# Sparse-attention prologue: all indexer head pairs first, with a projection product in pieces between them, and GpSimd taking four weight splits

## The edit

All twelve head pairs come before the samples. Between them PE does the four prompt tiles of unit 3 (`BESIDE`) in twelve pieces; its fifth tile stays behind the indexer. The last six head pairs alternate between two pairs of banks, and so do the sample chunks. The split of unit 4 moves into the sample chunks (ACT and DVE). POOL makes `w_lo` of units 5 to 8, which DVE made. The 31 bisection steps are dealt anew, and one round of `find` and `mark` for the longest prompt block moves from the key unit into attention.

```diff
-BITS = {3: (7, 2), 4: (4, 2), 5: (4, 2), 6: (4, 2), 7: (4, 0)}
+BITS = {3: (2, 2), 4: (4, 3), 5: (4, 3), 6: (4, 3), 7: (6, 0)}
-LONG_ROUNDS_P = (1, 2, 4, 5, 7, 8, 9, 10, 12, 13, 14)
+LONG_ROUNDS_P = (1, 2, 4, 5, 7, 8, 9, 10, 11, 12, 13, 14)
+BESIDE = INDEX_AFTER + 1
+GROUPS = ((0, 1), (2, 3), (4,))
-        by_pool = [KI]
+        by_pool = [KI] + list(range(BESIDE + 2, V + 1))
...
+        def pair_bank(n):
+            return 4 if n >= PAIRS // 2 and n % 2 else 2
+        def sample_bank(m, c):
+            return 0 if (3 * m + c) % 2 else 2
...
 # index_pe
-            for n in range(PAIRS_AHEAD):
+            for n in range(PAIRS):
                 head_pair(n)
+                if n < PAIRS - 1:
+                    part_q(n)
+                if n == PAIRS - 2:
+                    part_q(n + 1)
                 if n == 1:
                     turn(INDEX_AFTER, 0)
                     turn(INDEX_AFTER, 1)
-            pe.wait_ge(turned_out, n_turned_out[INDEX_AFTER, 1])
             for m in range(NB // 2):
                 for c, (k0, w) in enumerate(chunks(KEYS)):
                     samples(m, c, k0, w)
                     if m:
                         sel(m - 1, c, k0, w)
-                    if c:
-                        head_pair(PAIRS_AHEAD + 2 * m + c - 1)
...
+            def part_q(n):
+                u = BESIDE
+                ...
+                if n == 0:
+                    lower_part(pe, u)
+                    free(u, 0)
+                t, third = divmod(n, 3)
+                out = psum[:, t // 2, WU * (t % 2):WU * (t % 2) + WU]
+                for k in ((0, 1, 2), (3, 4, 5), (6, 7))[third]:
+                    for i, (x, ww) in enumerate(((a_hi_0, wh), (a_hi_0, wl), (a_lo_0, wh))):
+                        last = pe.matmul(out, x[:, k, P * t:P * t + P], ww[:, k, :],
+                                         start=(k == 0 and i == 0), stop=(k == KC - 1 and i == 2), skip_group_check=True)
+                if third == 2 and t % 2:
+                    last.then_inc(product, 1)
...
 # index_act
-            for i in range(PAIRS_AHEAD):
-                if i == 2:
-                    turn_out(INDEX_AFTER, 0)
-                    turn_out(INDEX_AFTER, 1)
+            for i in range(PAIRS):
                 relu_pair(i)
+                if i in (2, 4):
+                    turn_out(INDEX_AFTER, (i - 2) // 2)
+                if i in (7, PAIRS - 2):
+                    take_q(i // (PAIRS - 2))
...
+                    if (m, c) == (1, 1):
+                        split_hi(BESIDE + 1)
...
 # project, DVE
-                if 1 <= i < V and i + 1 not in by_pool:
+                if 1 <= i < V and i != BESIDE and i + 1 not in by_pool:
                     split_lo(i + 1)
...
                     if i == KU:
                         count_above()
-                        find([3])
-                        mark([3])
...
 # index_dve
+                        if (m, c) == (2, 1):
+                            split_lo(BESIDE + 1)
...
 # POOL
-            for u in by_pool:
+            def split_lo_pool(u):
                 n = (OFFSET[u + 1] - OFFSET[u]) // P
                 pool.wait_ge(w_hi_ready, n_w_hi_ready[u])
                 pool.tensor_tensor(w_lo(u)[:, 0:n], w_raw[u % 2][:, 0:n], f32(w_hi(u)[:, 0:n]), ALU.subtract)\
                     .then_inc(w_lo_pool, 1)
+            split_lo_pool(KI)
...
+            for u in by_pool[1:]:
+                split_lo_pool(u)
```

More of the change, by code:

```diff
@@ L242, in bass_hybrid_step @@
         LAST = {name: BASE[name] + len(ks) - 1 for name, ks in PH}
-        by_pool = [KI]
+        by_pool = [KI] + list(range(BESIDE + 2, V + 1))
         by_proj = [u for u, (name, _, k) in enumerate(UNITS) if k == PC]
-        products_of = [KC if u in by_proj else 2 for u in range(NU)]
+        products_of = [KC if u in by_proj else len(GROUPS) if u == BESIDE else 2 for u in range(NU)]
         by_act = [u for u, (name, _, _) in enumerate(UNITS) if name in ("qkv", "gmlp_v")]
@@ L257, in bass_hybrid_step @@
         product, n_product = sem("product"), counts([(u, j) for u in range(NU) for j in range(products_of[u])])
-        free_act, n_free_act = sem("free_act"), counts([(u, j) for u in by_act for j in range(2)])
+        free_act, n_free_act = sem("free_act"), counts([(u, j) for u in by_act for j in range(products_of[u])])
         free_dve, n_free_dve = sem("free_dve"), counts([(u, j) for u in by_dve for j in range(2)])
@@ L297, in bass_hybrid_step @@
         idx_p = [(j, h) for h0 in (0, 4) for j in (3, 2, 1) for h in range(h0, h0 + 4)]
-        PAIRS_AHEAD = 4
+        PAIRS = len(idx_p) // 2
         idx_p_ready, n_idx_p_ready = sem("idx_p_ready"), counts(range(len(idx_p)))
@@ L515, in _, with index_pe @@
             sp.wait_ge(s_y, 16 * KC)
-        def index_pe(pe, turn):
+        def pair_bank(n):
+            return 4 if n >= PAIRS // 2 and n % 2 else 2
+        def sample_bank(m, c):
+            return 0 if (3 * m + c) % 2 else 2
+        def index_pe(pe, turn, part_q):
             pe.wait_ge(free_act, n_free_act[INDEX_AFTER, 1])
@@ L527, in samples @@
                     pe.wait_ge(kidx_new, n_kidx_new[m])
-                if m or c:
-                    pe.wait_ge(relu_s_act, n_relu_s_act[divmod(3 * m + c - 1, 3)])
-                    pe.wait_ge(relu_s_dve, n_relu_s_dve[divmod(3 * m + c - 1, 3)])
+                if m == 0 and c < 2:
+                    if c:
+                        pe.wait_ge(free_act, n_free_act[BESIDE, 1])
+                    else:
+                        pe.wait_ge(relu_p_ready, n_relu_p_ready[2 * (PAIRS - 2) + 1])
+                else:
+                    pe.wait_ge(relu_s_act, n_relu_s_act[divmod(3 * m + c - 2, 3)])
+                    pe.wait_ge(relu_s_dve, n_relu_s_dve[divmod(3 * m + c - 2, 3)])
                 for r in range(2):
                     rows = slice(DI * r, DI * r + DI)
-                    pe.matmul(psum[:, r, 0:w], qi_two[rows, m, :], kidx_b[m % 2][rows, k0:k0 + w],
+                    pe.matmul(psum[:, sample_bank(m, c) + r, 0:w], qi_two[rows, m, :], kidx_b[m % 2][rows, k0:k0 + w],
                               start=True, stop=True).then_inc(idx_s_ready, 1)
@@ L540, in sel @@
                     pe.wait_ge(w_sel_ready, n_w_sel_ready[0])
+                    pe.wait_ge(relu_p_ready, len(n_relu_p_ready))
                 pe.wait_ge(relu_s_act, n_relu_s_act[m, c])
@@ L550, in head_pair @@
             def head_pair(n):
-                if n:
-                    pe.wait_ge(relu_p_ready, n_relu_p_ready[2 * n - 1])
+                if n == PAIRS // 2:
+                    pe.wait_ge(turned_out, n_turned_out[INDEX_AFTER, 1])
+                before = n - 1 if n <= PAIRS // 2 else n - 2
+                if n and pair_bank(before) == pair_bank(n):
+                    pe.wait_ge(relu_p_ready, n_relu_p_ready[2 * before + 1])
                 for half in range(2):
@@ L556, in head_pair @@
                     rows, w = slice(DI * half, DI * half + DI), P * (j + 1)
-                    pe.matmul(psum[:, 2 + half, 0:w], qiT[rows, h // 2, P * j:P * j + P],
+                    pe.matmul(psum[:, pair_bank(n) + half, 0:w], qiT[rows, h // 2, P * j:P * j + P],
                               kiT[rows, 0:w], start=True, stop=True).then_inc(idx_p_ready, 1)
-            for n in range(PAIRS_AHEAD):
+            for n in range(PAIRS):
                 head_pair(n)
+                if n < PAIRS - 1:
+                    part_q(n)
+                if n == PAIRS - 2:
+                    part_q(n + 1)
                 if n == 1:
@@ L677, in free @@
                 elif u - 1 in by_act:
-                    pe.wait_ge(free_act, n_free_act[u - 1, j])
+                    pe.wait_ge(free_act, n_free_act[u - 1, j + (u - 1 == BESIDE)])
                 elif u >= 1:
@@ L728, in product_a @@
                 for j, tiles in enumerate((range(4), (4,))):
+                    if u == BESIDE and j == 0:
+                        continue
                     free(u, j)
-                    if u == INDEX_AFTER + 1 and j:
-                        pe.wait_ge(relu_p_ready, len(n_relu_p_ready))
                     if ready and j == 0:
@@ L759, in product_a @@
                     extra(u, j)
+            def part_q(n):
+                u = BESIDE
+                wh = w_hi(u)[:, :].rearrange("p (k c) -> p k c", k=KC)
+                wl = w_lo(u)[:, :].rearrange("p (k c) -> p k c", k=KC)
+                if n == 0:
[9 more added lines that the diff above has]
+                    last.then_inc(product, 1)
             def product_ki(u, hi, lo):
@@ L884, in _ @@
                 if i == INDEX_AFTER:
-                    index_pe(pe, turn)
+                    index_pe(pe, turn, part_q)
             attention_pe(pe, open_output)
@@ L908, in _, with index_act @@
                     product_b(FIRST[f"ple{l}"] + 1 + i, up_hi[l], up_lo[l], T // 2, operand(f"ple{l}") if i == 0 else None)
-        def index_act(act, turn_out, take_scores):
```

(48 more changed lines are left out.)

## What the kernel has to compute

```python
z = h @ w_in                      # q 1024 | k 256 | v 256 | qi 512 | ki 64 | wi 8
q = partial_rope(rms_norm(q, q_g), pos)
k = partial_rope(rms_norm(k, k_g), pos)
qi = partial_rope(qi, pos); ki = partial_rope(ki, pos)
# indexer: 8 heads of 64
s = einsum('bqhd,bkd->bqhk', qi, ki) * IDX_DIM ** -0.5
score = einsum('bqhk,bqh->bqk', relu(s), wi * N_IDX_HEADS ** -0.5)
score = where(admissible, score, NEG_INF)
_, idx = top_k(score, k_sel)      # 128 of 512 keys (prompt), 256 of 1040 (samples)
# softmax attention over the chosen keys, then h @ w_out
```

## The kernel as it stood

| what | value |
|---|---|
| time, median of 3 | 1630.68 us (1626.75 to 1632.0) |
| the profiled execution's own time | 1627.68 us |
| its span | 1625.9 us |
| PE busy | 1585.4 us (98%) |
| DVE busy | 926.9 us (57%) |
| ACT busy | 628.5 us (39%) |
| POOL busy | 165.4 us (10%) |
| chain that ended last: PE | 90% |
| chain that ended last: DVE | 5% |
| granted clock, mean | 0.996 |

### Its profile

One profiled execution on the slowest core, in us unless ns is written; L12 is line 12 of the kernel. 1 busy time (PEld: TensorE's weight loads), 2 busy tenths in 40 slices (PEclk: granted clock), 3 DMA queues, 4 the chain that ended last, 5 costly groups with the idle time before them and its releaser, 6 DMA issues.

```text
span 1625.9 us, 25930 instructions
## 1 busy us (share of the span) xinstructions
PE 1585.4 (98%) x11137; PEld 1530.5 (94%) x11146; DVE 926.9 (57%) x1303; ACT 628.5 (39%) x968; POOL 165.4 (10%) x269
## 2 busy tenths in 40 slices
PE   7899899999999999999999999999999999999998
PEld 7479767999999999999999999999999999999998
DVE  5478887536662566346647435546652566256643
ACT  6458556433331333123444442434321333123441
POOL 1000000031110011001112100121100110001200
PEclk9999999999999999999999999999999999999999
DMA  6102572122222122211221212322122122221221
GB/s 224 56 30 76 205 279 83 40 74 78 79 78 78 54 77 79 83 73 65 103 95 59 96 70 77 109 78 73 61 101 78 52 78 78 78 78 59 98 95 49
DMA packets 27427, 141.43 MB, mean 87 GB/s; under 512 B 3392, under 2 KB 7104, under 8 KB 14128
## 3 DMA queue, kind: packets, MB, share of 16 engines
q1 hardware_dynamic: 25520, 131.61, 23.2%
q10 hardware_dynamic: 1024, 5.35, 0.9%
q0 software_dynamic: 768, 2.81, 0.5%
HBM read 134.19 MB, written 5.43 MB: 86 GB/s over the span
## 4 chain that ended last, share of the span: by engine, by line
PE 90%; DVE 5%; ACT 2%; issue 1%; DMA 1%; SPq 0%; POOL 0%; DVEq 0%; ACTq 0%
PE psum L692 74%; PE psum L756 8%; PE psum L796 2%; DVE stat L1331 1%; DVE score_p L1460 1%; DVE best L1454 1%; PE psum L745 1%; PE psum L640 1%; PE psum L610 1%; PE psum L557 1%; PE psum L590 1%; PE psum L872 0%; DMA xT<-in_xT 0%; PE psum L770 0%; DVE v_tok L1592 0%
## 5 line engine op out<-in xcount | busy, mean ns | idle before, releaser
L692 PE MATMUL psum<-a_hi,w_hi 128*128 128x320 f32 (+2 forms) x1440 | 329.7, 310 | 1.9 <-DVE w_lo L1382 1.5
L692 PE MATMUL psum<-a_lo,w_hi 128*128 128x320 f32 (+2 forms) x1440 | 327.9, 309 | 0.0
L692 PE MATMUL psum<-a_hi,w_lo 128*128 128x320 f32 (+2 forms) x1440 | 327.9, 309 | 0.0
L692 PE MATMUL psum<-g_hi,w_hi 128*128 128x320 f32 (+2 forms) x1312 | 299.5, 309 | 0.4
L692 PE MATMUL psum<-g_hi,w_lo 128*128 128x320 f32 (+2 forms) x1312 | 298.6, 309 | 0.0
L692 PE MATMUL psum<-g_lo,w_hi 128*128 128x320 f32 (+2 forms) x1312 | 298.4, 309 | 0.0
L1382 DVE TENSOR_TENSOR w_lo<-w_raw,w_hi 128x2048 fp32r<-128x2048 f32 (+1 forms) x101 | 227.1, 2249 | 117.5 <-ACT w_hi L1053 117.2
L1053 ACT ACTIVATE w_hi<-w_raw 128x2048 fp32r<-128x2048 f32 (+2 forms) x102 | 189.6, 1859 | 174.2 <-PE psum L692 172.1
L692 PEld LDWEIGHTS psum<-a_hi,w_hi 128*128 128x128 f32 x1440 | 250.7, 188 | 3.4 <-DVE w_lo L1382 1.7
L692 PEld LDWEIGHTS psum<-a_lo,w_hi 128*128 128x128 f32 x1440 | 251.2, 188 | 0.0
L692 PEld LDWEIGHTS psum<-a_hi,w_lo 128*128 128x128 f32 x1440 | 251.1, 188 | 0.0
(11 more groups left out here) (223 smaller groups left out, 1813.4 us busy)
## 6 DMA issues: line engine op xcount, KB each, us to landing
w_raw<-in_weights SPq DMA_DIRECT2D x93, 1024.0 KB, 4.8
key_b<-in_keyT SPq DMA_DIRECT2D x8, 1024.0 KB, 10.7
w_raw<-in_weights SPq DMA_DIRECT2D x8, 768.0 KB, 4.1
val_b<-in_val ACTq DMA_DIRECT2D x5, 1024.0 KB, 6.4
val_b<-in_val SPq DMA_DIRECT2D x3, 1024.0 KB, 10.9
xT<-in_xT SPq DMA_DIRECT2D x2, 1280.0 KB, 7.0
out_yT<-xT SPq DMA_DIRECT2D x8, 320.0 KB, 2.2
kidx_b<-in_kidxT SPq DMA_DIRECT2D x8, 256.0 KB, 4.0
```

The lines of the kernel that those rows point to most:

```text
L692: last = pe.matmul(psum[:, 2 * j + bank, 0:t1 - t0], w[:, k, P * j:P * j + P], x[:, k, t0:t1], start=(k == 0 and n == 0), stop=(k == K - 1 ...
```

## A guess before measuring

PE was taken as full from 94.4 us, but not the indexer's limit, since banks refill only after their relu. Terms -6 + 1.5 + 1.3 - 0.3 = -3.5 us gave 1627.0 us, range 1621.5 to 1632.

## On the chip

The edit hardly moved the run time (+0.35%).

| kernel | median us | lowest to highest | executions |
|---|---|---|---|
| before | 1630.33 | 1625.9 to 1633.31 | 19 |
| after | 1635.87 | 1631.39 to 1638.69 | 19 |

After against before the ratio is 1.0035, 95% interval 1.0027 to 1.0043: the change costs 5.5 us, where the forecast of 1627.0 us was a gain of 3.3. The profiled execution after took 1637.05 us (span 1635.3), 1.2 us more than its median; that of before took 2.7 us less than its own. So the two traces stand 9.4 us apart, and the medians 5.5.

The account below looks back on a forecast made before the run.

Parts of the forecast that it names:

- The indexer ends at 100 instead of 94.4 us: Indexer on PE: unit 3 then owes PE 2.9 instead of 14.4 us, so later units could start 6 us earlier.
- The terms up to the samples: New indexer before the samples: head pairs 11.3 us, pieces 11.5, transposes 1.1, waits about 2.5; written sum 26.5 us.
- 3.5 of waits: PE in the new indexer: about 2.5 us of waits around the head pairs, 1 us with the sample chunks.
- POOL needs 5.4 to 8.7 us where 5.7 are free: POOL's 2048-column subtraction, between rounding and product: 5.4 us hardly costs, 8.7 delays the key unit about 6; 1.5 taken.
- my lower bound: POOL's subtraction of 2048 columns: about 5.4 us, judged by its own 640-column addition.
- The strongest way to the other side: Units 5 and 7: POOL beside busy DVE needs over 9 us, PE waits, near 1633 us; slower by over 0.3%: 0.10.
- The round moved out of the key unit: Find and mark round: saves little in the key unit (0.3 us), costs 1.3 us (0.61 and 0.69) in attention.
- Attention keeps what the key unit gains: Start of attention: it hangs on the key unit, so attention keeps most of the summed -3.5 us.

Follow-up runs that it names:

- better dealing: Kernel after with DVE subtracting, bisection dealt anew with one step and the count in the value unit, key unit's transposes behind its last tile: 1623.34 us, 0.996 of before.

## Afterwards

### Why the prediction was wrong

The main cause of the loss is the way in which POOL's subtraction stops DVE. While POOL works on two inputs in SBUF (4.75 us for each unit of 256 output columns), a DVE instruction with two inputs in SBUF waits until POOL's instruction ends. A unit's reciprocal on DVE starts both what leads to POOL (ACT normalises, then rounds) and DVE's next bisection steps; with three steps behind the reciprocals of units 4 to 6, DVE's rotation of the queries (`partial_rope`) began just when POOL did, and a multiply of 0.32 us took 4.7. The rotation is what the transposes on PE wait for: 8.7 us in four waits, the longest 4.0. Shown by taking either side away: with DVE subtracting again, and nothing else changed, the kernel took 1628.3 us (0.9992 of before, against 1.0035); with one step per unit moved ahead of the reciprocal, so that the rotation is over when POOL starts, 1629.8 us (0.9992); with POOL made to wait for the rotation, 1630.7 us (1.0004); with POOL's subtraction cut into 16 instructions, 1627.4 us (0.9979).

Put in one after the other, the parts of the change give 0.9976 (the new indexer), 0.9987 (and the round moved into attention), 0.9992 (and the new dealing) and 1.0035 (and POOL). In us that is -3.9, +1.8, +0.8 and +7.0, each uncertain by 2 to 3; only the first and the last are clear of noise. The forecast had -6, +1.0, nothing and +1.5.

Point by point:

- **The indexer ends at 100 instead of 94.4 us, with unit 3's four tiles done, worth 6 us.** Right in kind; the stretch gained more than forecast and the kernel less. (The terms up to the samples add up to 26.4 us, not to the 26.5 written, which changes nothing.) The indexer ended at 96.8 us, PE's idle time in it fell from 9.4 us to 1.2, where 3.5 of waits were allowed for, and unit 4's product ended 9 us earlier. By itself, with the dealing and the subtraction as before, the new indexer took 1627.75 us (0.9976), a gain of 2.4 us between the medians and 3.9 by the ratio. Two losses stand between: DVE's bisection, which had no idle time left before the reciprocals of units 3 to 5 (the key unit's rotation came 4.8 us earlier), and PE's clock: in that run's trace the first attention scores of the samples ran at 0.50 and took 3.61 us, against 1.00 and 1.87 in the trace before.
- **POOL needs 5.4 to 8.7 us where 5.7 are free, so it costs PE 1.5 us.** This is the step that failed: the term of 1.5 us measured 7.0. POOL took 4.75 us, less than my lower bound, and PE did not wait for it once. I had priced POOL by its own duration and had counted DVE's relief as free. DVE was spared 9.2 us (four times 2.3) and lost about 16.4: 3.2 once, and 4.4 in each of three rotations. The wait that I had priced exists too, but behind the larger one: with the rotation out of POOL's way, PE waited 2.3 us for POOL, in three waits. The strongest way to the other side that I named, a POOL slowed by DVE, had the sides the wrong way round; that its 1633 us lies near the 1635.87 measured is chance.
- **The round moved out of the key unit costs 1.3 us and saves 0.3.** Neither shown nor refuted: the new indexer with the round moved took 1628.32 us (0.9987), without the move 1627.75 (0.9976), with intervals that overlap.
- **The dealing of the bisection.** I had not given it a term. Without POOL it costs little (1628.3 us with the new dealing and DVE subtracting; 1628.32 with the old one, both with the round moved). What it did was to place the rotation on POOL's start.
- **Attention keeps what the key unit gains, since its start hangs on that unit.** Right in kind, and it held for the loss as well: the key unit's rotation ended at 184.2 us instead of 182.2, and behind it PE, which had waited 4 us, did the transposes in 2.4 instead of 1.1 to 1.3 us and the value unit's last tile in 4.5 instead of 2.9. With that tile done during the wait, the kernel after took 1633.67 us (1.002), so about 2 of the 5.5 us are this tail.

The trace before held a sign of the failed step. The 576-column split by which I measured POOL ran beside DVE's additions of 640 columns, which have two inputs in SBUF. POOL's row of the timeline, and three of those additions in the chain:

```profile
19.11 2.44 POOL L1739 TENSOR_TENSOR w_lo<-w_raw,w_hi 128x576 fp32r<-128x576 f32 x1 [18.06 <-ACT w_hi L1053]
```

```profile
19.44 0.83 DVE square_sum L1413
20.37 1.88 DVE square_sum L1413
22.34 0.83 DVE square_sum L1413
```

One addition took 1.88 instead of 0.83 us. By the proportion of the 2048-column subtraction (4.6 us outside a rotation) 576 columns would take about 1.3 us, an estimate, so POOL's own 2.44 us probably held a wait as well; no run took that apart.

In the kernel before, POOL's part cost nothing that could be measured (1631.06 us, 1.0005): DVE lost 3.1 us per unit there too, but was spared 2.3, and the rest came out of 1.2 us of idle time. With the new indexer it costs something under either dealing: 4.3 thousandths under the new one, and 2.8 under the old one (1.0004 with POOL, 0.9976 with DVE subtracting). There POOL's own duration counts: unit 3's reciprocal came late, and PE stood still once for 3.3 us until POOL had finished.

With DVE subtracting, two steps behind each reciprocal, one step and the count moved behind the key unit's rotation, and the last value tile in front of the transposes, the kernel took 1623.34 us (0.996, 0.9948 to 0.9973); with the wait before the first sample scores filled with idle matmuls, 1620.12 us (0.9944, 0.9931 to 0.9956).

Most of the spread between executions of one kernel goes with PE's clock: of 23 executions of the kernel before, the fastest (1625.9 us) had a mean granted clock of 0.998 and the slowest (1633.07) 0.992. The executions after lie between 0.989 and 0.995. What stays open is why the clock falls at the start of attention in one execution and not in another: with POOL's part alone put into the kernel before, PE waited 3.0 us there instead of 2.8, and the scores took 3.61 us instead of 1.87.

### What to carry to other kernels

Before work goes from DVE to POOL, list what DVE runs at that time: each of its instructions with two inputs in SBUF can be held up for one whole POOL instruction, so what counts is which of them meets POOL's start and who waits for it. Cut the POOL work into pieces, or start it behind the DVE instruction that others wait for. A gain on PE that ends in a wait for DVE can be lost twice, once as the wait (4.0 us here at the key unit) and once in the clock after it (4.5 instead of 2.9 us for the tile behind it).

### What the runs showed of the hardware

- One POOL instruction holds back one DVE instruction for its whole length: 4.7 us for a multiply of 160 columns (0.32 alone), 3.3 us for a step on one column (0.16 alone). With POOL's work in pieces of 128 columns the wait is about 0.25 us per multiply. The Trainium skill, in "SBUF — State Buffer", section "Who interferes with whom", says that a DVE instruction with two SBUF inputs contends with a GpSimd instruction that reads SBUF, that the port pair they share is an exclusive lock, and that the order of issue decides who blocks. The traces agree, in both directions: the multiply that had begun at 143.22 us took its 0.33 us, and POOL's instruction, begun at 143.23, took 4.77 us there, as the other two that met a rotation took 4.80, against 4.63 where no such multiply had begun (109.69 us).
- The same section says that DVE instructions with at most one SBUF input do not contend outside the two-port modes. The trace agrees: the bisection's pass over 1040 columns took 1.29 us beside POOL (at 109.50 us, POOL from 109.69) and 1.30 us without it.
- POOL subtracted 128x2048 in 4.6 to 4.8 us in one instruction, 5.6 in eight and 6.7 to 7.35 in sixteen. The Trainium skill's "GPSIMD Engine Reference", section "Elementwise — side-by-side cycle accounting", gives 4497 ns for an addition of 2048 columns in f32, near to it. The 576-column split in the trace before (2.44 us, beside DVE's additions) made a bad measure for it.
- Behind waits of 4.0 us (after) and 4.5 us (better dealing) the granted clock of 180 to 200 us was 0.67 and 0.74, a mixture of the two levels of 1.2 and 2.4 GHz. In the kernel after it was 0.50 (1.2 GHz) during the first sample scores (195.0 to 199.5 us), and the eight matmuls took 3.61 us; in the kernel before it was 1.00 (190.6 to 194.0), and they took 1.87. Where 4.5 us of idle matmuls stood in place of the wait, the clock stayed at 1.00 and the scores took 1.87 us. Those matmuls, work without a use, were worth 3.2 us between the medians of five executions each.
